# An eight-core encoder trunk: transfers over 128 partitions, outputs by halves of heads, shorter norms, and identity products ahead of the first matmul

### Which function is being tuned?

```python
def rmsnorm(x, g):
    return x * lax.rsqrt(jnp.mean(x * x, axis=-1, keepdims=True) + EPS) * g
def gla_chunk(S, q, k, v, g):           # g: log of the gate, after log_sigmoid / 16
    b = jnp.cumsum(g, axis=1)
    o_inter = jnp.einsum('bthd,bhde->bthe', q * jnp.exp(b), S)
    decay = jnp.exp(jnp.where(mask, b[:, :, None] - b[:, None, :], -jnp.inf))
    A = jnp.einsum('bthd,bshd,btshd->bhts', q, k, decay)
    o_intra = jnp.einsum('bhts,bshe->bthe', A, v)
    k_dec = k * jnp.exp(b[:, -1][:, None] - b)
    S_new = jnp.exp(b[:, -1])[..., None] * S + jnp.einsum('bshd,bshe->bhde', k_dec, v)
    return S_new, o_inter + o_intra
def gla_mixer(...):                     # 4 heads, q/k 128 wide, v 256 wide
    q, k, v, r, gdown = split(h @ w_in)
    g = log_sigmoid(gdown @ w_gate_up + b_gate) / 16
    o = rmsnorm per head(o) * head_gain
    return (o * silu(r)) @ w_out, S
def conv_ffn(h, buf, w_up, conv_w, conv_b, w_down):     # D 1024, FF 2816
    z = h @ w_up
    zc, new_buf = causal_dwconv(z, buf, conv_w)
    gate, up = split(zc + conv_b)
    return (silu(gate) * up) @ w_down, new_buf
# per layer: x += mixer(rmsnorm(x)); x += conv_ffn(rmsnorm(x)); at the end rmsnorm(x)
```

### What does the change do?

- The earlier rows are loaded as 4 transfers of 128 rows (105 and padding), one per tile, in place of 2 of 105. `x_later` and the output `y` go over 128 rows, not 92; the rows are rotated so that the 92 stand first.
- `wgd` is loaded after the x tiles and `wgu` after unit 1, not between the first x tiles.
- `s0` (now in two tiles) and `x_later` are loaded from unit 12 on, ahead of unit 13, when the v products are done, not after all of `g_full`.
- TensorE makes 19 products of the identity with ones, 128 columns each, before its first real product.
- The first inverse norms use a root of ScalarE and one Newton step; ScalarE squares the norms for the earlier keys into `rbc2`, and copies `gd` between two of its square sums. Heads are taken in the order 1, 0, 2, 3.
- The head outputs are made in two halves, with state products and new-state products between them, and each half has a norm, a gated `og` and a transpose of its own. ScalarE copies the new states out of PSUM, and VectorE completes them in `FFN0`.
- The other row norms have two VectorE operations per Newton step in place of three. The products with `wl` stand last in a phase's second unit.

```diff
-            if u == UO + 1:
-                sp.wait_ge(sem["g_full"], KT)
-                sp.dma_start(s0[:, :, :], s0_in).then_inc(sem["s0_done"], 16)
+            if u == UO:
                 sp.wait_ge(sem["ss_done"], 1)
-                sp.dma_start(x[0:R, :], x_later_in).then_inc(sem["x_in_done"], 16)
+                sp.dma_start(x[:, :], x_later_in).then_inc(sem["x_in_done"], 16)
+                sp.wait_ge(sem["v_full"], 2)
+                sp.dma_start(s0_first[:, :, :], s0_in[:, 0:3, :]).then_inc(sem["s0_done"], 16)
+                sp.dma_start(s0_last[:, :], s0_in[:, 3, :]).then_inc(sem["s0_done"], 16)
...
-        for half in range(2):
-            sp.dma_start(before[0:PR, 2 * half:2 * half + 2, :],
-                         before_in[half]).then_inc(before_here[half], 16)
+        for t in range(PT):
+            sp.dma_start(before[:, t, :], before_in[t]).then_inc(before_here[t], 16)
...
             sp.dma_start(y_out[:, half * BANK:(half + 1) * BANK],
-                         x[0:R, half * BANK:(half + 1) * BANK]).then_inc(sem["y_saved"], 16)
+                         x[:, half * BANK:(half + 1) * BANK]).then_inc(sem["y_saved"], 16)
...
         pe.wait_ge(sem["consts"], 1)
+        for _ in range(19):
+            pe.matmul(ps[:, 1, 0:P], ident[:, :], ones[:, :], start=True, stop=True, skip_group_check=True)
...
+        state_products(0, 0)
+        state_products(0, 1)
+        pe.wait_ge(sem["kw_done"], 1)
+        for h in range(HEADS):
+            mm = pe.transpose(ps[:, 0, h * P:(h + 1) * P], kw[:, h, :], ident[:, :])
+        mm.then_inc(sem["kw_full"], 1)
+        state_products(1, 0)
...
+        pe.wait_ge(sem["s0_done"], 32)
+        head_outputs(0)
+        state_products(1, 1)
         pe.wait_ge(sem["krows_done"], 1)
         add_states(0)
-        add_states(1)
+        head_outputs(1)
...
         turn_half(0, 0)
-        turn_half(0, 1)
+        add_states(1)
         project(UO, range(2)).then_inc(sem["units_used"], 1)
         project(UO + 1, range(2)).then_inc(sem["units_used"], 1)
+        turn_half(0, 1)
...
+        def newton(stage):
+            cs = slice(stage, stage + 1)
+            r, m, t = rn[0:R, cs], ms[0:R, cs], nt[0:R, cs]
+            dve.scalar_tensor_tensor(out=t, in0=r, scalar=r, in1=m, op0=ALU.mult, op1=ALU.mult)
             dve.drain()
+            return dve.scalar_tensor_tensor(out=r, in0=t, scalar=1.5, in1=r, op0=ALU.add, op1=ALU.mult)
...
-        inverse_norm(ROWS0, D, PT + 1)
+        quick_inverse_norm(0, ROWS0, D, P, PT + 1)
...
         for t in range(PT):
-            act.wait_ge(before_here[t // 2], 16)
+            if t == 2:
+                act.drain()
+                act.wait_ge(sem["gd_full"], 1)
+                for half in range(2):
+                    ins = act.copy(gd[:, cols(half)], ps[0:GDROWS, half, 0:HALFC])
+                ins.then_inc(sem["gd_out"], 1)
+            act.wait_ge(before_here[t], 16)
...
+        def gated_heads(half):
+            dve.wait_ge(sem["o_sq"], half + 1)
+            quick_inverse_norm(1 + half, RN_HEAD + 2 * half, DV, P, 2)
...
+        gated_heads(0)
+        ahead(11)
         split_half(0, 0)
+        gated_heads(1)
+        ahead(UO)
         split_half(0, 1)
-        ahead(UO)
-        new_state(0)
-        ahead(UO + 1)
-        new_state(1)
-        ahead(GLA_UNITS - 2)
+        ahead(GLA_UNITS - 3)
```

More of the change, by code:

```diff
@@ L293, in build @@
     w0_in = [nc.alloc_semaphore(f"w0_in{i}") for i in range(3)]
-    before_here = [nc.alloc_semaphore(f"before_here{i}") for i in range(2)]
+    before_here = [nc.alloc_semaphore(f"before_here{i}") for i in range(PT)]
     xt_done = [nc.alloc_semaphore(f"xt_done{i}") for i in range(KT // 2)]
@@ L419, in first_products @@
                 pe.matmul(out, hi, wh[:, hs, blk, cut], start=first, stop=False, skip_group_check=True)
-                pe.matmul(out, hi, wl[s][:, blk, cut], start=False, stop=False, skip_group_check=True)
             if between:
+                pe.wait_ge(sem["lo_done"], NTH[u] + 1)
+                for out, hi, lo, blk, cut, first, last in products:
+                    pe.matmul(out, hi, wl[s][:, blk, cut], start=False, stop=False, skip_group_check=True)
                 between()
@@ L424, in first_products @@
             for out, hi, lo, blk, cut, first, last in products:
-                mm = pe.matmul(out, lo, wh[:, hs, blk, cut], start=False, stop=last, skip_group_check=True)
+                mm = pe.matmul(out, lo, wh[:, hs, blk, cut], start=False, stop=last and between is not None,
+                               skip_group_check=True)
+            if not between:
+                pe.wait_ge(sem["lo_done"], NTH[u] + 1)
+                for out, hi, lo, blk, cut, first, last in products:
+                    mm = pe.matmul(out, hi, wl[s][:, blk, cut], start=False, stop=last, skip_group_check=True)
             mm.then_inc(sem["units_used"], 1)
@@ L505, in _ @@
         pe.wait_ge(sem["gd_done"], 1)
-        for h in range(HEADS):
-            pe.wait_ge(sem["k_done"], h + 1)
+        for n, h in enumerate(BY_HEAD):
+            pe.wait_ge(sem["k_done"], n + 1)
             for half in range(2):
@@ L582, in _ @@
             scores(m)
[L585 to L601, removed]
@@ L604, in _, with state_products @@
[L604 to L615, removed]
+        def state_products(c, j):
+            pe.wait_ge(sem["g_lo_done"], 4 * j + 4)
+            products = []
+            for kk in range(4):
+                m = 4 * j + kk
+                for h in (2 * c, 2 * c + 1):
+                    hs = slice(h * P, (h + 1) * P)
+                    products.append((ps[:, 2 + h, 0:DV], g_hi[:, m, hs], g_lo[:, m, hs], kk,
+                                     slice((h % 2) * DV, (h % 2 + 1) * DV), m == 0, m == KT - 1))
+            parts(UV + 2 * c + j, products)
@@ new lines, in head_outputs @@
+        def head_outputs(half):
+            for h in (2 * half, 2 * half + 1):
+                pe.wait_ge(sem["state_done"], h + 1)
+                out = ps[:, B_X + h // 2, (h % 2) * DV:(h % 2 + 1) * DV]
+                pe.matmul(out, AT[:, h, :], v[:, h * DV:(h + 1) * DV], start=True, stop=False, skip_group_check=True)
+                pe.matmul(out, q_seq[:, h, :], s0_head(h), start=False, stop=False, skip_group_check=True)
+                mm = pe.matmul(out, q_win[:, h, :], state[:, h, :], start=False, stop=True, skip_group_check=True)
+            mm.then_inc(sem["o_full"], 1)
@@ L752, in refined, with mean_square @@
             return dve.scalar_tensor_tensor(out=r, in0=t, scalar=1.5, in1=r, op0=ALU.add, op1=ALU.mult)
[L754 to L761, removed]
-            dve.drain()
-            bits = nt[0:rows, cs].bitcast(I32)
-            dve.tensor_scalar(bits, ms[0:rows, cs].bitcast(I32), 1, None, ALU.logical_shift_right)
-            dve.drain()
-            dve.tensor_scalar(rn[0:rows, cs].bitcast(I32), bits, -1, ROOT_BITS, ALU.mult, ALU.add)
+        def mean_square(stage):
+            cs = slice(stage, stage + 1)
+            dve.wait_ge(sem["ss_done"], 2 * stage)
+            dve.tensor_scalar(nt[0:R, cs], ss[0:R, cs], -0.5 / D, -0.5 * EPS, ALU.mult, ALU.add)
+            dve.drain()
+            dve.wait_ge(sem["ss_done"], 2 * stage + 1)
+            return dve.scalar_tensor_tensor(out=ms[0:R, cs], in0=ss[0:R, SS_LATER:SS_LATER + 1], scalar=-0.5 / D,
+                                            in1=nt[0:R, cs], op0=ALU.mult, op1=ALU.add)
@@ L767, in inverse_norm, with quick_inverse_norm @@
             for _ in range(3):
                 dve.drain()
-                ins = refined(rn[0:rows, cs], ms[0:rows, cs], nt[0:rows, cs])
+                ins = newton(stage)
             dve.drain()
             return ins
[L773 to L778, removed]
+        def quick_inverse_norm(n, c, size, rows, width):
+            cs = slice(c, c + width)
@@ L956, in _ @@
         dve.tensor_tensor(q_seq[:, :, S0:P], qT[:, :, S0:P], eq[:, :, S0:P], ALU.mult).then_inc(sem["qs_done"], 1)
[L957 to L961, removed]
+        ahead(9)
+        ahead(10)
+        def gated_heads(half):
+            dve.wait_ge(sem["o_sq"], half + 1)
+            quick_inverse_norm(1 + half, RN_HEAD + 2 * half, DV, P, 2)
             for h in (2 * half, 2 * half + 1):
                 ins = dve.scalar_tensor_tensor(out=og[:, h * DV:(h + 1) * DV],
-                                               in0=ps[:, B_X + h // 2, (h % 2) * DV:(h % 2 + 1) * DV],
+                                               in0=ps[:, B_X + half, (h % 2) * DV:(h % 2 + 1) * DV],
                                                scalar=rn[:, RN_HEAD + h:RN_HEAD + h + 1], in1=sr[:, h * DV:(h + 1) * DV],
@@ L1065, in _ @@
                 split_half(ph.stage, half)
+            ahead(ph.chunk_unit[0] - 2)
             row_norm(ph.stage)
@@ L1085, in _ @@
                     ahead(u + 2)
+                if n == 0 and g in (2, 3):
+                    new_state(g - 2)
```

(39 more changed lines are left out.)

102 lines of the change are left out of this document (62 added, 40 removed).

### What did one profiled run look like?

One profiled execution on the slowest core, in us unless ns is written; L12 is line 12 of the kernel. 1 busy time (PEld: TensorE's weight loads), 2 busy tenths in 40 slices (PEclk: granted clock), 3 DMA queues, 4 the chain that ended last, 5 costly groups with the idle time before them and its releaser, 6 DMA issues.

```text
span 435.6 us, 5060 instructions; the slowest of 8 cores (423.5 to 435.6 us)
## 1 busy us (share of the span) xinstructions
PE 395.6 (91%) x1730; PEld 262.2 (60%) x1730; DVE 304.4 (70%) x527; ACT 262.4 (60%) x423; POOL 1.4 (0%) x10
## 2 busy tenths in 40 slices
PE   1996899999998788999999999899998999999990
PEld 1996647788886555655655644566455555556630
DVE  1634688879642877997767866897669977777532
ACT  3652468963273238886677784675646777767530
POOL 1000000000000000000000000000000000000000
PEclk9997899999999689999999999999999999999997
DMA  7999269200069999999999999999999999992001
GB/s 173 316 253 336 103 199 290 91 0 2 0 219 333 342 320 362 316 339 345 345 338 342 348 334 339 325 332 347 341 340 337 342 342 321 342 361 89 2 8 36
DMA packets 17106, 111.62 MB, mean 256 GB/s; under 512 B 2022, under 2 KB 2278, under 8 KB 4318
## 3 DMA queue, kind: packets, MB, share of 16 engines
q1 hardware_dynamic: 17056, 111.10, 76.5%
q10 hardware_dynamic: 24, 0.20, 0.1%
HBM read 109.66 MB, written 1.62 MB: 255 GB/s over the span
## 4 chain that ended last, share of the span: by engine, by line
PE 65%; DVE 11%; DMA 9%; ACT 6%; SPq 3%; issue 2%; DVEq 2%; ACTq 0%
PE ps L706 20%; PE ps L409 9%; PE ps L406 9%; PE ps L405 9%; DVE wl L742 6%; DMA raw<-w_units 5%; DMA before<-x_before 4%; PE ps L520 3%; ACT wh L1113 2%; PE ps L696 2%; PE ps L480 2%; PE ps L576 2%; PE ps L578 1%; PE ps L579 1%; PE ps L558 1%
## 5 line engine op out<-in xcount | busy, mean ns | idle before, releaser
L742 DVE TENSOR_TENSOR wl<-raw,wh 128x2048 fp32r<-128x2048 f32 x67 | 152.4, 2290 | 26.4 <-ACT wh L1113 23.7
L1113 ACT ACTIVATE wh<-raw 128x2048 fp32r<-128x2048 f32 x67 | 127.4, 1909 | 30.3 <-DMA raw<-w_units 16.9
L706 PE MATMUL ps<-raw,hh 128*92 128x512 f32 x208 | 92.8, 592 | 0.0
L405 PE MATMUL ps<-wh,xh 128*92 128x512 f32 x200 | 85.5, 428 | 0.0
L406 PE MATMUL ps<-wh,xl 128*92 128x512 f32 x200 | 78.8, 394 | 0.0
L1029 DVE SCALAR_TENSOR_TENSOR y<-zp,par,y 128x92 f32<-128x92 f32 x192 | 47.8, 310 | 30.3 <-ACTq L1309 28.0
L706 PEld LDWEIGHTS ps<-raw,hh 128*92 128x92 f32 x208 | 32.8, 160 | 46.6 <-issue 44.2
L409 PE MATMUL ps<-wl,xh 128*92 128x512 f32 x200 | 54.6, 395 | 4.3 <-DVE wl L742 4.3
L409 PEld LDWEIGHTS ps<-wl,xh 128*92 128x92 f32 x200 | 31.3, 158 | 20.0 <-DVE wl L742 5.7
L406 PEld LDWEIGHTS ps<-wh,xl 128*92 128x92 f32 x200 | 31.7, 158 | 15.7 <-issue 3.8
L405 PEld LDWEIGHTS ps<-wh,xh 128*92 128x92 f32 x200 | 31.6, 158 | 15.5 <-issue 3.5
(11 more groups left out here) (188 smaller groups left out, 511.0 us busy)
## 6 DMA issues: line engine op xcount, KB each, us to landing
raw<-w_units SPq DMA_DIRECT2D x97, 1024.0 KB, 16.6
xt<-x_t SPq DMA_DIRECT2D x4, 548.0 KB, 10.1
before<-x_before SPq DMA_DIRECT2D x2, 840.0 KB, 17.4
raw<-w_units SPq DMA_DIRECT2D x4, 256.0 KB, 9.6
states<-snew SPq DMA_DIRECT2D x1, 1024.0 KB, 14.5
x<-x_rows SPq DMA_DIRECT2D x1, 512.0 KB
s<-state SPq DMA_DIRECT2D x1, 512.0 KB, 9.5
gfin<-norm_final SPq DMA_DIRECT2D x1, 512.0 KB, 16.1
```

Source lines behind the costliest of these rows:

```text
L405: pe.matmul(out, hi, wh[:, hs, blk, cut], start=first, stop=False, skip_group_check=True)
L706: mm = pe.matmul(ps[0:R, B_D + half, :], hh[:, r, f, :], raw[slot(u)][:, 2 * f + half, :], start=(g == 0 and f == 0), stop=(g == ph.groups ...
L742: dve.tensor_tensor(wl[s][:, :, :], raw[s][:, :, :], wh[:, hs, :, :].bitcast(F32), ALU.subtract).then_inc(sem["lo_done"], 1)
L1113: act.activation(wh[:, hi_slot(u), :, :], raw[slot(u)][:, :, :], ACT.Copy).then_inc(sem["hi_done"], 1)
```

### How fast was the old version?

| what | value |
|---|---|
| time, median of 3 runs | 437.9 us (437.58 to 438.86) |
| time of the profiled execution | 437.4 us |
| span of the slowest core (core 0), mean granted clock | 435.6 us, 0.971 |
| span of the fastest core (core 2), mean granted clock | 423.5 us, 0.989 |
| TensorE matmul busy, core 0 | 395.6 us (91%) |
| VectorE / ScalarE busy, core 0 | 304.4 us (70%) / 262.4 us (60%) |
| read from HBM | 109.66 MB, 255 GB/s over the span |
| wait of TensorE for `diag`, cores 0 / 2 / 5 | 3.6 / 1.4 / 6.2 us |
| granted clock from 32 to 64 us, cores 0 / 2 | 0.84 / 1.00 |

### What happened to the run time?

Run time went down by 3.8%.

The changed kernel took 421.98 us against 438.38 us of the kernel before beside it (medians of four executions each); the ratio is 0.9618 (95% interval 0.9571 to 0.9665), so 3.8% faster. The forecast was 420 us. Executions in which one die ran at a lower clock are left out of the ratio.

What follows compares the result with a forecast made beforehand. TensorE was taken to bound the kernel, busy throughout 180 to 240 us at full clock. Savings of 7 + 6 + 1.5 + 2 + 1.5 = 18 us from 437.9 gave 420 us, range 412 to 428.

Steps and rivals of the forecast that it cites:

- The wait for the inverse norms at 35 us: TensorE's 3.6 us wait before the diagonals' broadcast ends, plus about 5 us of lowered clock; 7 of the 8.7 us counted.
- The wait for the gated heads: 4.7 us for og plus 3.4 us of clock; halves of heads and early s0 and x_later loads save 6 us.
- Time saved early reaches the end almost whole: TensorE bounds the kernel from 180 to 240 us, weights some ten units ahead, so savings before 180 us reach the end.
- what I feared: Regrouped stage makes new waits as ScalarE and VectorE keep fixed order, clock falls behind each: 441 us; chance of slower 0.04.
- The output's transfer: At the end, last output issued at 430.1 us, span ending at 435.6: a 128-row transfer may save 1.5 us.
- The other norms: Shorter row norms at three transitions and the end, about 0.6 us each: 2 us saved.
- The identity products: With the moved small weights, they lie in the opening wait for x tiles: 0 to 1 us.
- New states off VectorE: New states moved out of VectorE's way give some of the 1.8 us wait for x: 1.5 us.

### Why was the prediction right, and where it was not?

The forecast was 420 us (412 to 428), and 421.98 us was measured, against 438.38. The main cause is that TensorE no longer waits, with a lowered clock behind each wait, for tiles and units that land late and for the norms behind them: the first down product of the first ConvFFN, which is where the attention stage ends, starts at 162.9 us on the mean of the cores instead of 176.6, and at most at 164.3 us instead of 182.6. The output's transfer gave 3 us more, and 3 to 5 us were given back behind the weight transfers.

- **The wait for the inverse norms at 35 us: right in its mechanism, its size near.** I counted 7 us. The products after it start 7.8 us sooner on the mean of the cores, 8.7 on core 0. About half of it is the height of the transfers: with 105 rows in each early tile and all else as changed, the kernel took 427.4 us, the squares of the last tile started 3.1 us later (3.8 on core 0), the wait came back (2.5 us on the mean) and the products started 4.2 us later, 3.3 against other runs on the same chip. The rest is left for the shorter norm, the copy of `gd` and the other early changes, which no run undid alone. The mean clock from 32 to 64 us was 0.93 before, 1.00 after, 0.95 with 105 rows. What the lower of the clock's two levels (1.2 and 2.4 GHz) costs shows behind the other long wait of the kernel before, that of 4.7 us for the gated heads on core 0: the products of the output projection took 0.43 us each, 0.23 in the changed kernel. The Trainium skill, "TensorE: Matmul & The Clock Gate", Part 1, says that the throttled state is the default and that activity releases it; the trace agrees: products after a wait of 4.7 us took 0.43 us, without one 0.23.
- **The wait for the gated heads: gone, but hardly by the halves, to which I gave most of it.** I put 6 us on the handling by halves with state products in between and on the early loads of state and x, and priced only the loads' bytes, at 2.6 us. With the heads handled in one piece and the loads early the kernel took 422.6 us, the same ratio as the changed kernel, and TensorE waited 1.5 us, at full clock. With both undone it waited 3.5 us, and the stretch from the last scores to the first down product took 59.7 us instead of 54.9. So the two together are worth 4.8 us, 3.6 the loads and 1.1 the halves, and the step that failed is the cause: ScalarE and VectorE had the rounding of a weight unit ahead of the norms, and held TensorE until it had landed. The chain of waits of the kernel before, core 0, shows it:

```profile
123.58 13.91 DMA raw<-w_units
...
137.51 1.92 ACT wh L1113
139.45 2.29 DVE wl L742
...
146.99 0.43 PE ps L650
```

  The unit landed at 137.5 us and kept VectorE to 141.7 us, while the last head product had started at 135.7 us; the last row is one of the slow products behind. The early loads let the unit land in time. With the loads alone undone the kernel took 429.3 us. No core waited for the gated heads then, so the halves do hide the norms, but four cores waited 3.2 to 4.5 us for the state, which the halves need sooner, and the state products that free the slots stood behind that wait, so that the next weights started some 7 us later than in the changed kernel.
- **Time saved early reaches the end almost whole: wrong.** I read the weight transfers as some ten units ahead. In both kernels about 6 of the 12 slots held a landed unit at 180 to 200 us, and the units for the others were on their way; at 230 us it was 5.6 slots before and 4.4 in the changed kernel (means of the cores). The first to the last down product took 242.4 us before and 245.4 after on the mean, 242.3 and 247.6 on the slowest cores. TensorE started the phases 19 us sooner, but the weights, of which the ring takes a new one only when an old one is used, started again after their pause only about 10 us sooner (111 us, not 121, on core 0). The time from issue to landing of a unit rose from 19.2 to 23.2 us, and in the changed kernel's own trace a unit shows how this becomes a wait:

```profile
213.52 24.11 DMA raw<-w_units
...
237.65 1.91 ACT wh L1160
239.56 0.62 ACTq L1348
...
240.22 0.88 PE ps L722 x4
```

  This is the chain of waits of the slowest core. A unit of the next phase landed 24.1 us after its issue; ScalarE waited for it with a finished z behind, which TensorE needed at once, and TensorE stood 3.9 us, with the clock at 0.86 from 235 to 260 us. With that z moved ahead of the unit this wait vanished, and at like landing times the phases took 3 to 4 us less, but a wait for the hidden rows took a part of its place, and the kernel took 421.2 us. With seven eighths of the 1 MB store of the states left out the landing took 21.8 us and the wait 1.7 us, in 420.1 us; the changed kernel issues this store at 179 us, in the first ConvFFN, where the kernel before had it at 157 us. So the give-back has two parts, a fixed order and a lead over the transfers that is used up; how much a better order, or the store at its old place, would return was not tried. It is also what I feared, and priced at 441 us: a new wait behind a fixed order, with the clock down after it, at 3 to 5 us.
- **The output's transfer: right in kind, half in size.** I counted 1.5 us. From the issue of the last store to the end it was 5.5 us before and is 2.5 us. With the output stored over 92 rows again, from the last product to the end took 10.6 us instead of 7.3: 3.3 us on the mean, 3.0 on six cores. The Trainium skill, "DMA: Bandwidth & Descriptors", section "Why a DMA increments its semaphore by 16 and not by 1", says that the number of engines is the largest one up to 16 that divides the outermost dimension on both sides, which makes 4 for 92 rows and 16 for 128. The trace agrees for 92: the engines were 0.21 busy at 73 GB/s, and 4 of 16 are 0.25; with 128 rows they were up to 0.67 busy.
- **The other norms: 2 us counted for four of them, about 1.4 found for three.** Where hardly any wait for weights was left, in two cores of the run with loads and halves both undone, the phases, with two of the norms in them, took 241.1 and 241.3 us, against 242.2 us on most cores before. From the last product to the issue of the last store it was 5.2 us on every core before and is 4.8 us. That the norms alone did it in the phases was not tried.
- **The identity products: 0 to 1 us counted, at most some tenths found.** Without them, and with the output over 92 rows, the r products started at 44.2 us, where two kernels on the same chip that kept them had 43.6 and 44.1.
- **New states off VectorE: 1.5 us counted.** The wait of 1.8 us for x is gone. With the early loads and the halves both undone the stretch from the last scores to the first down product was still 2.1 us shorter than before (59.7 against 61.8); that this is the new states' part was not tried alone.

The parts that missed went both ways: 3 us in place of 1.5 for the output and 18.3 us (182.6 to 164.3, the latest core of each) in place of 14.5 ahead of the phases, against 3 to 5 us given back that the sum did not have. That the total came within 2 us of the forecast is in part luck: these misses largely cancel.

### What carries over to other kernels?

An engine that takes its work in a fixed order makes everything behind a wait late: when its next item may wait for a transfer, put what another engine needs now ahead of it. Before counting a saving as whole, see what refills the buffers: here the transfers started 10 us sooner for 19 us of TensorE, and the lead was spent. When a change has an order and a load that serve each other, undo both together as well as each alone, since one undone alone can cost more than both: 429.3 us against 425.1, though in their own stage the prices add up (3.6 and 1.1 us alone, 4.8 together), and the difference lies in what follows.

### What did the runs show of the hardware that was not expected?

- Tiles of 105 rows landed later than tiles of 128 rows with a fifth more bytes: a median of 18.4 us from issue to landing against 14.7 on core 0. The core's engines counted as busy either way: a share of 1.03 at 241 GB/s from 20 to 33 us (core 2, 105 rows), 1.00 at 337 GB/s from 20 to 30 us (core 5, 128 rows); from 20 to 30 us all eight cores have 227 to 263 GB/s with 105 rows and 334 to 347 with 128. By the Trainium skill's rule above 105 rows would use 15 engines, one fewer; that alone would make 316 out of 337 (an estimate, 15 sixteenths), not 241, and the rest is open.
- The landing time of a weight unit differs between cores and runs with nothing changed about it: 21.9 to 24.3 us over the cores of the changed kernel, 25.8 on the mean in a run that altered only the two ends. The phases' length goes with it: 242.6 us on the core with 21.9 us, 247.7 us on that with 24.3, and 248.3 us on the mean of the run with 25.8, against 245.4. So kernels run on different chips or at different times compare to 2 or 3 us at best.
